# Input projection: weights loaded by column chunks, and the sample tile's four column chunks on four groups of 32 output partitions

## What was changed

The weights are loaded in chunks of 512 columns (the last of 288), each in two transfers because they lie in two tensors; the matmuls of the first tile wait for the chunk rather than for the step of the contraction. In the sample tile all four chunks are computed in one double loop: at each step of the contraction the four chunks in turn, chunk i into partitions 32i to 32i + 31 of bank i. The copies out of PSUM read those partitions.

```diff
@@ ScalarE (VectorE's copy changes in the same way)
+                        lo = c // 512 * NSAMP if m == TILES - 1 else 0
-                        act.activation(S.h_tok[0:ROWS[m], m, c:c + n], acc[j % 4][0:ROWS[m], 0:n],
+                        act.activation(S.h_tok[0:ROWS[m], m, c:c + n], acc[j % 4][lo:lo + ROWS[m], 0:n],
                                        ACT.Copy).then_inc(out_a, 1)
@@ TensorE
-                if kind == "t":
+                if kind == "t" and m == TILES - 1:
+                    if c > 0:
+                        continue
+                    pe.wait_ge(tp_used, 2 * m + 2)
+                    pe.wait_ge(out_a, NT // 2 - 2)
+                    pe.wait_ge(out_v, NT // 2 - 2)
+                    for k in range(KD):
+                        for i in range(4):
+                            n = min(512, COLS - 512 * i)
+                            mm = pe.matmul(acc[i][i * NSAMP:(i + 1) * NSAMP, 0:n], xnT(k)[:, m * P:m * P + NSAMP],
+                                           S.w_tok[k][:, 512 * i:512 * i + n], start=(k == 0), stop=(k == KD - 1))
+                            if k == KD - 1:
+                                mm.then_inc(mm_ok, 1)
+                elif kind == "t":
                     n = min(512, COLS - c)
                     pe.wait_ge(tp_used, 2 * m + 2)
+                    if m == 0:
+                        pe.wait_ge(w_in[c // 512], 32)
                     for k in range(KD):
-                        if j == 0:
-                            pe.wait_ge(w_in[k], 16)
                         mm = pe.matmul(acc[j % 4][0:ROWS[m], 0:n], xnT(k)[:, m * P:m * P + ROWS[m]],
                                        S.w_tok[k][:, c:c + n], start=(k == 0), stop=(k == KD - 1))
@@ loading, in the stage of masks
-            for k in range(KD):
-                sp.dma_start(S.w_tok[k], w[:, k, CONV_CH:IN_DIM]).then_inc(S.w_in[k], 16)
+            for c in range(0, COLS, 512):
+                n = min(512, COLS - c)
+                cols = slice(CONV_CH + c, CONV_CH + c + n)
+                sp.dma_start(S.w_first[:, :, c:c + n], w[:, 0:3, cols]).then_inc(S.w_in[c // 512], 16)
+                sp.dma_start(S.w_rest[:, :, c:c + n], w[:, 3:KD, cols]).then_inc(S.w_in[c // 512], 16)
```

More of the change, by code:

```diff
@@ L332, in _ @@
                     n = min(512, COLS - c)
+                    lo = c // 512 * NSAMP if m == TILES - 1 else 0
                     dve.tensor_copy(S.h_tok[0:ROWS[m], m, c:c + n],
-                                    acc[j % 4][0:ROWS[m], 0:n]).then_inc(out_v, 1)
+                                    acc[j % 4][lo:lo + ROWS[m], 0:n]).then_inc(out_v, 1)
                 if kind == "c":
@@ L2253, in shared_weights @@
     S.w_tok = [flat[:, k * COLS:(k + 1) * COLS] for k in range(3)] + [S.w_rest[:, k, :] for k in range(KD - 3)]
-    S.w_in = [a.sem(f"w_in{k}") for k in range(KD)]
+    S.w_first = flat[:, 0:3 * COLS].rearrange("p (k n) -> p k n", k=3)
+    S.w_in = [a.sem(f"w_in{c}") for c in range(4)]
 def shared_delta(nc, ctx, S):
```

## The program it belongs to

```python
xn = rmsnorm(x, norm1)          # 512 + 32 rows, 1024 columns
h = xn @ w_in                   # w_in: 1024 x 3360
conv_out, new_conv = causal_conv(h[..., OFF_CONV:OFF_Z], conv_buf, gdn_conv_w)   # the first 1536 columns
# the other 1824 columns: gates, queries, keys and values, used token by token
...                             # delta rule, three attentions, output projection, a layer of experts
```

## The kernel as it stood

| | |
|---|---|
| time, median of 3 runs | 2172.02 us (2162.55 to 2184.38) |
| span of the profiled execution | 2181.2 us |
| PE busy | 1607.1 us (74%) |
| DVE busy | 1465.2 us (67%) |
| ACT busy | 497.7 us (23%) |
| POOL busy | 830.1 us (38%) |
| L398 (the changed matmuls), from first to last start | 24.8 to 153.0 us |

### Profiler output for the unedited kernel

How to read it: one execution, slowest core, us unless ns; L and a number is a source line. 1 busy time by engine, 2 the same in 40 slices (tenths; PEclk the granted TensorE clock), 3 DMA queues, 4 the chain that set the end, 5 groups by cost and what they waited for, 6 DMA issues and landing times. The chain is left out here.

```text
span 2181.2 us, 19317 instructions
## 1 busy us (share of the span) xinstructions
PE 1607.1 (74%) x5420; PEld 845.1 (39%) x5420; DVE 1465.2 (67%) x3504; ACT 497.7 (23%) x1355; POOL 830.1 (38%) x733
## 2 busy tenths in 40 slices
PE   5999669777866777776767786667667565777767
PEld 3548559765423332333333343323333232332321
DVE  3224454333388779979789888799577776784854
ACT  1213232112114321243112342212111111111211
POOL 0001034310043443344434444333766556562442
PEclk9999879766989798888888899899778787789989
DMA  4201030015479999989999899999899999999997
GB/s 188 80 4 39 29 122 1 1 42 211 137 320 375 381 416 419 393 326 413 418 419 419 325 419 412 418 420 420 299 399 417 417 417 383 418 394 410 389 420 317
DMA packets 111218, 667.67 MB, mean 306 GB/s; under 512 B 13132, under 2 KB 18540, under 8 KB 41288
## 3 DMA queue, kind: packets, MB, share of 16 engines
q0 software_dynamic: 83456, 587.24, 66.4%
q1 hardware_dynamic: 27656, 79.19, 9.7%
HBM read 657.59 MB, written 12.29 MB: 307 GB/s over the span
## 5 line engine op out<-in xcount | busy, mean ns | idle before, releaser
L1717 POOL DMA_INDIRECT ex_uv<-in_peer_uv_dram,ex_pick x544 | 669.3, 1230 | 879.9 <-PE ex_out L1810 353.9
L1810 PE MATMUL ex_out<-ex_uv,ex_diag 128*128 128x512 f32 (+1 forms) x1404 | 763.3, 688 | 289.8 <-ACT ex_diag L1789 260.1
L1732 DVE CUSTOM_DVE_ANT_0 ex_uv<-ex_uv,ex_xn 128x1024 f32<-128x1024 f32 x544 | 656.4, 1220 | 170.6 <-DMA ex_uv<-in_peer_uv_dram,ex_pick 163.4
L1810 PEld LDWEIGHTS ex_out<-ex_uv,ex_diag 128*128 128x128 f32 (+1 forms) x1404 | 272.9, 207 | 712.3 <-ACT ex_diag L1789 423.3
L1751 DVE SCALAR_TENSOR_TENSOR ex_hres<-ex_uv,ex_w,ex_hres 128x1024 f32<-128x1024 f32 x193 | 246.3, 1276 | 0.0
L1777 ACT ACTIVATE ex_ge<-ex_dots 128x2 f32<-128x2 f32 x272 | 55.3, 203 | 806.1 <-DVE ex_dots L1732 805.9
L1789 ACT ACTIVATE ex_diag<-sc_ident,ex_w 128x128 f32<-128x128 f32 x319 | 124.5, 391 | 200.0 <-DVE ex_w L1742 199.8
L1995 PE MATMUL r_pq<-ex_ring,r_xnT 128*128 128x512 f32 (+1 forms) x160 | 83.8, 665 | 26.3 <-DMA ex_ring<-in_peer_wq_dram 18.2
L1152 POOL DMA_INDIRECT sa_region<-in_cache_rows_dram,sa_page_row x64 | 72.0, 1126 | 21.4 <-issue 19.2
L398 PE MATMUL pj_acc<-sw_w_rest,sh_mixX 128*128 128x512 f32 (+3 forms) x160 | 64.5, 546 | 0.0
L333 DVE COPY sh_h_tok<-pj_acc 128x512 f32<-128x512 f32 (+3 forms) x10 | 5.7, 572 | 79.1 <-PE pj_acc L398 79.1
(11 more groups left out here) (463 smaller groups left out, 2153.1 us busy)
## 6 DMA issues: line engine op xcount, KB each, us to landing
ex_ring<-in_peer_wq_dram SPq DMA_DIRECT2D x40, 512.0 KB, 10.6
ex_ring<-in_w_o_dram SPq DMA_DIRECT2D x24, 512.0 KB, 10.7
ex_uv<-in_peer_uv_dram,ex_pick POOLq DMA_INDIRECT x544, 13.5
pj_w_conv<-in_w_in_dram SPq DMA_DIRECT2D x3, 2048.0 KB, 8.0
sw_w_rest<-in_w_in_dram SPq DMA_DIRECT2D x5, 912.0 KB, 16.2
as_win<-in_win_rows_dram SPq DMA_DIRECT2D x8, 512.0 KB, 7.9
out_dram<-in_state_win_kv_dram SPq DMA_DIRECT2D x1, 4064.0 KB
sg_cs<-in_w_in_dram SPq DMA_DIRECT2D x3, 912.0 KB, 10.1
```

Source lines behind the costliest of these rows:

```text
L1717: pool.indirect_dma_start(self.uv[:, j % SLOTS, :], None, self.I["peer_uv"], bass.IndirectOffsetOnAxis(self.pick[:, m % 2, k:k + 1], 0))\
L1732: dve.tensor_tensor_reduce(u, u, self.xn[:, m % 2, :], 1.0, 0.0, ALU.mult, ALU.add, self.dots[:, n // BATCH % 2, at:at + 1])\
L1810: mm = pe.matmul(self.out[0:r, half, :], self.diag[:, i % D_SLOTS, 0:r], self.uv[:, s, c:c + 512], start=(j == ours[0]), stop=(j == ours[-1]))
```

## Timing with the edit

New time over old: 0.9958, so close to no change.

The changed kernel takes 2171.39 us (median of 20 runs, 2158.07 to 2179.09); the kernel before, run beside it, takes 2182.72 us (2162.55 to 2197.04). The ratio is 0.9958 with a 95% interval of 0.994 to 0.9977, so the change saves 0.42%, or 0.0042 x 2182.72 = 9.2 us (5.0 to 13.1).

A forecast was written before the change was run, and what follows sets the result against it. The prediction took TensorE to bound the kernel where the change acts: 24.6 - 13.8 - 0.6 = about 10 us saved, 2172 - 10 = 2162 us, or 2161 with the cases weighed, range 2145 to 2177.

The forecast's parts named there:

- What bounds the stretch.: Input projection: TensorE bounds it, matmuls following one another at full granted clock without waits; later stages in series pass the saving on.
- If matmuls start in program order, only the second of one product overlaps the first of the next: Sample tile, likeliest case: a contraction step costs four times 0.43 us, the tile 13.8 us instead of 24.6.
- the full overlap: Sample tile: all four chunks overlap, leaving 16 instructions' time, 6.9 us; 17 us saved; no chance given.
- The new loading order should be worth nothing.: Weight loading: first matmul at 24.84 us follows VectorE's copy, not a weight; nothing waits for the shorter pieces; 0 us.
- The copy ahead of the tile, 0.6 us: Before the sample tile: it must wait for the copy of the chunk before it, some 0.6 us lost.
- The time.: Whole kernel: about 10 us saved, 2161 us; faster by over 1% 0.14, within 1% 0.79, slower by over 1% 0.07.

## Review

### Why the prediction was near in its gain and wrong in two of its steps

The main cause of the measured gain is the sample tile: its four chunks, on four groups of 32 output partitions, run side by side, and TensorE needs 7.07 us for the 64 instructions instead of 24.6. With its waits the tile saves 16.0 us; the new loading order gives back 3.35 us. What is left, 12.4 us at the start of the convolution, agrees with the 9.2 us (5.0 to 13.1) of the run times. With the tile changed alone and the weights loaded as before, the kernel took 2169.73 us against 2182.53, a ratio of 0.9935 (0.9909 to 0.9962).

- *What bounds the stretch.* The prediction said that TensorE does, without gaps and at full clock, and that the later stages pass a saving on. The convolution's start moved by 12.4 us, and the run times fell by an amount whose interval holds that. The first six matmuls were not at the full pace: they took 4.99 us, most of them about twice the 0.43 us of the later ones, which changes the sum by 0.3 us only.
- *"If matmuls start in program order, only the second of one product overlaps the first of the next": 13.8 us for the tile, 10 saved. This step failed.* The two instructions of a product do follow one another on their group, but the other groups don't wait for them: all four run at once. In the timeline the short fourth chunk begins step 3 of the contraction at 134.78 us, while an instruction of step 2 of the longer three starts at 135.16. The tile then costs what the longest chunk costs alone, 16 x 0.43 = 6.9 us, the full overlap that the prediction had not held for the likeliest case. That it takes the groups was shown by putting all four chunks into one group: 24.6 us again. The Trainium skill, "TensorEngine Tiling (Array Packing)", section "Theoretical Speedup", puts the bound at four times for a dimension of 32 or less; 24.6 / 7.07 = 3.5 here, as one chunk is shorter than the rest. The Trainium skill, "TensorE: Matmul & The Clock Gate", section "The mechanism", says that matmuls start and end strictly in program order; the two starts at 134.78 and 135.16 don't agree with it, and the measurement decides.
- *"The new loading order should be worth nothing." This step failed too, by 3.35 us.* The prediction looked for a wait for weights, and there is none. It missed who issues the transfers: SyncE was held up until 18.70 us instead of 8.72, longer than VectorE worked on its masks in that stage (until 15.28 us). So the stage's closing barrier now waited for SyncE, and the projection began 3.35 us later. With the last two chunks' transfers issued after the barrier the first matmul was back at 24.84 us. That kernel took 0.992 (0.989 to 0.995) of the time before, the whole change as made 0.9958 (0.994 to 0.9977); the intervals overlap, so it is the timeline that shows the 3.35 us. With the new loading alone the kernel took 1.001 (0.9982 to 1.0037) of the time before.
- *The copy ahead of the tile, 0.6 us.* It measured 0.64. A second wait was not foreseen: the chunks end together, so the convolution waits 0.84 us for VectorE's copy out of a bank.
- *The time.* The gain of about 10 us is near the measured 9.2 by luck: 6 us more were saved in the tile than forecast and 3.35 lost in the loading. The forecast time of 2161 us lies 10 us below the measured 2171.39 for another reason: it starts from 2172.02 us, the median of three runs, and over 20 runs the same kernel took 2182.72.

The profiles' own difference of 24.9 us would have misled. 11.5 us of it are the delta stage, a later stage that both kernels share, at a granted clock of 0.86 instead of 0.78. From that stage's first large matmuls to the next stage the kernel before took 213.3 us, the changed one 201.7 and the one with the new loading alone 201.4. With the tile changed alone it took 210.7, and in three other variants with the new loads 209.1 to 211.8. So the new loads don't bring the short stage in every profile, and what decides it was not shown.

### What to carry to other kernels

Matmuls with only 32 output partitions can be laid on different groups of 32, here each in a bank of its own, and four of them together then cost what the longest costs; issue them in turn, because chunk after chunk the same four groups took 19.5 us instead of 7.07. Before making a load finer, look at the engine that issues it and at the barrier it must reach: the time that issuing takes can hold a stage open (18.70 us instead of 8.72 here) although nobody waits for the data. And compare two profiles stage by stage with the granted clock beside them before putting their whole difference down to a change.

### What the runs showed of the hardware that was not expected

- With four groups in turn, the first four matmul instructions, one on each group (three of 512 columns, one of 288), had all started 0.3 us into the tile, less than the 0.43 us that one of 512 takes alone.
- Running ahead has a bound. With chunk after chunk, the next group's first instruction started only when the thirteenth of sixteen of the group before it did, with three still to start: a group seems to hold four matmul instructions, the running one among them, before TensorE's later instructions are held back. At such seams only four instructions overlap, which gives the 19.5 us. The four groups in turn agree with it: the short chunk got about 0.8 us ahead and then kept the pace of the others (its step 3 at 134.78 us against 135.59, its step 4 at 135.64 against 136.45), each of its steps starting just after the other groups began the step before. That this is a queue for each group is argued from these two traces, not shown.
- The ends seem to have been counted in program order all the same. ScalarE's first copy waits for the first increment of a counter that every chunk raises with its last instruction. It started at 140.08 us, when the long chunks were through, although from 139.8 us on only the three instructions of 512 columns that started at 139.46 are left in the timeline and the short chunk has none. The copies rely on that order, as chunk 0 is copied at the first increment.
- The issue of one transfer held SyncE for 5.97 us when the transfers of two chunks had been issued just ahead of it, and the issue of the same transfer took 0.37 us when it came 10 us later. What exactly SyncE waits for wasn't tried.
